# FoX attention: scores and value products by pairs of key tiles, with one statistics buffer

## What was changed

SS becomes one buffer of two banks, and ST has two buffers for each head. The value products of two key tiles are issued together, after the scores of the next two. The step "o" (reading O out) and the step "u" (the row sums) of a round come one tile and one tile later in the order.

```diff
-        SS = [P.ps(f"SS{q}", [128, 2, TB]) for q in two]
-        ST = [P.ps(f"ST{h}", [128, TB]) for h in two]
+        SS = P.ps("SS", [128, 2, TB])
+        ST = [[P.ps(f"ST{e}{h}", [128, TB]) for h in two] for e in two]
...
-                    if R > 0 and j == 0:
+                    if R > 0 and j == 1:
                         order.append(("o", R - 1, 0))
-                    if R > 0 and j == 2:
+                    if R > 0 and j == 3:
                         order.append(("u", R - 1, 0))
...
-            late = None
+            pair, ready = [], []
...
-                    if ns > 1:
-                        pe.wait_ge(s["m_rdy"], ns - 1)
+                    if ns > 0:
+                        pe.wait_ge(s["m_rdy"], ns)
                     for h in two:
-                        ins = M(SS[ns % 2][:, h, 0:w], Q2[p][h][:, t * 128:(t + 1) * 128], K2[p][h][:, c * TB:c * TB + w], start=True, stop=(c < Q))
+                        ins = M(SS[:, h, 0:w], Q2[p][h][:, t * 128:(t + 1) * 128], K2[p][h][:, c * TB:c * TB + w], start=True, stop=(c < Q))
...
                     for h in two:
-                        if nt > 0:
-                            pe.wait_ge(s["p_rdy"], 2 * nt - 1 + h)
-                        o, a, b = ST[h][:, lo:TB], slice(x * 128, (x + 1) * 128), slice(Q * TB + lo, (Q + 1) * TB)
+                        if nt > 1:
+                            pe.wait_ge(s["p_rdy"], 2 * nt - 3 + h)
+                        o, a, b = ST[nt % 2][h][:, lo:TB], slice(x * 128, (x + 1) * 128), slice(Q * TB + lo, (Q + 1) * TB)
...
                         ins.then_inc(s["t_rdy"], 1)
-                    if late is not None:
-                        values(*late)
-                    late = (R, x, nt)
+                    pair.append((R, x, nt))
                     nt += 1
+                    if len(pair) == 2:
+                        for tile in ready:
+                            values(*tile)
+                        ready, pair = pair, []
                 if k == "o" and R == NR - 1:
-                    values(*late)
+                    for tile in ready:
+                        values(*tile)
...
-                    V.tensor_reduce(nm[p][:, :, t, c:c + 1], SS[ns % 2][:, :, 0:width(t, c)], AX.X, ALU.max, negate=True).then_inc(s["m_rdy"], 1)
+                    V.tensor_reduce(nm[p][:, :, t, c:c + 1], SS[:, :, 0:width(t, c)], AX.X, ALU.max, negate=True).then_inc(s["m_rdy"], 1)
...
-                        A(prob[nt % NP][:, h, lo:TB], ST[h][:, lo:TB], ACT.Exp).then_inc(s["p_rdy"], 1)
+                        A(prob[nt % NP][:, h, lo:TB], ST[nt % 2][h][:, lo:TB], ACT.Exp).then_inc(s["p_rdy"], 1)
```

More of the change, by code:

```diff
@@ L1729, in _ @@
                             pe.wait_ge(a_in[b], 96)
-                    if ns > 1:
-                        pe.wait_ge(s["m_rdy"], ns - 1)
+                    if ns > 0:
+                        pe.wait_ge(s["m_rdy"], ns)
                     for h in two:
-                        ins = M(SS[ns % 2][:, h, 0:w], Q2[p][h][:, t * 128:(t + 1) * 128], K2[p][h][:, c * TB:c * TB + w], start=True, stop=(c < Q))
+                        ins = M(SS[:, h, 0:w], Q2[p][h][:, t * 128:(t + 1) * 128], K2[p][h][:, c * TB:c * TB + w], start=True, stop=(c < Q))
                         if c == Q:
-                            ins = M(SS[ns % 2][:, h, w - 128:w], identb[:], cmb[:], start=False, stop=True)
+                            ins = M(SS[:, h, w - 128:w], identb[:], cmb[:], start=False, stop=True)
                     ins.then_inc(s["s_rdy"], 1)
@@ L1758, in _ @@
                         if diag:
-                            ins = M(ST[h][:, lo:lo + 128], cmb[:], identb[:], start=False, stop=True)
+                            ins = M(ST[nt % 2][h][:, lo:lo + 128], cmb[:], identb[:], start=False, stop=True)
                         ins.then_inc(s["t_rdy"], 1)
-                    if late is not None:
-                        values(*late)
-                    late = (R, x, nt)
+                    pair.append((R, x, nt))
                     nt += 1
+                    if len(pair) == 2:
+                        for tile in ready:
+                            values(*tile)
+                        ready, pair = pair, []
                 if k == "o" and R == NR - 1:
-                    values(*late)
+                    for tile in ready:
+                        values(*tile)
                 if k == "u":
```

## The computation

```python
q = _rmsnorm(q, q_norm)
k = _rmsnorm(k, k_norm)
log_f = jax.nn.log_sigmoid((f_logit + b_f).astype(jnp.float32))
Ft = jnp.cumsum(log_f, axis=1).transpose(0, 2, 1)
...
def block(args):
    i, qi, Fi = args
    s = jnp.einsum("bqhd,bkhd->bhqk", qi, k, preferred_element_type=jnp.float32) * scale
    s = s + Fi[..., :, None] - Ft[:, :, None, :]
    qpos = i * FOX_BLOCK + jnp.arange(FOX_BLOCK)
    s = jnp.where(kpos[None, :] <= qpos[:, None], s, -jnp.inf)
    p = jax.nn.softmax(s, axis=-1)
    return jnp.einsum("bhqk,bkhd->bqhd", p.astype(v.dtype), v)
```

## Baseline

| | |
|---|---|
| median of 3 runs | 3008.51 us (3005.77 to 3010.51) |
| profiled execution, its own time | 3006.9 us |
| its span | 3005.1 us |
| PE busy | 2850.2 us (95%) |
| DVE busy | 1601.3 us (53%) |
| ACT busy | 1103.4 us (37%) |
| POOL busy | 1071.2 us (36%) |
| L1733 fx_SS matmuls, first and last start | 1033.9 and 2752.8 us |
| PE busy from 1030 to 1070 us | 31.27 of 40 us, granted clock 0.77 |
| PE busy from 1110 to 1150, 1150 to 1190, 1190 to 1230 us | 38.31, 39.75, 38.82 of 40 us, granted clock 1.00 |
| DVE busy in the same three | 32.98, 30.94, 33.06 of 40 us |

### Profiler output for the unedited kernel

The page is one execution under the profiler, slowest core; times in us unless marked ns, Lnnn a source line. Parts: engine busy times, 40 slices in busy tenths (PEclk is TensorE's granted clock), DMA queues, the critical chain, the costliest instruction groups (busy, mean ns, idle before and its releaser), DMA issues. The chain is left out here.

```text
span 3005.1 us, 67947 instructions
## 1 busy us (share of the span) xinstructions
PE 2850.2 (95%) x26454; PEld 2116.1 (70%) x26454; DVE 1601.3 (53%) x2372; ACT 1103.4 (37%) x2226; POOL 1071.2 (36%) x996
## 2 busy tenths in 40 slices
PE   7999989999999799989979999899999997998999
PEld 6878867777777554467768788677777775544777
DVE  5877732223222387767458777322333323877774
ACT  5124433333333234633151244333333332346331
POOL 5111122455555423632151111224555554246321
PEclk9999999999999899999989999999999998999999
DMA  6445443444444351266354455333444444412663
GB/s 206 156 139 174 156 113 97 117 120 126 129 128 131 118 140 40 86 200 206 116 192 157 141 171 164 110 93 114 130 128 132 128 130 123 134 41 85 203 206 113
DMA packets 443461, 405.17 MB, mean 135 GB/s; under 512 B 128808, under 2 KB 367784, under 8 KB 442888
## 3 DMA queue, kind: packets, MB, share of 16 engines
q1 hardware_dynamic: 378088, 368.07, 40.4%
q10 hardware_dynamic: 65056, 32.77, 4.1%
HBM read 261.47 MB, written 139.17 MB: 133 GB/s over the span
## 5 line engine op out<-in xcount | busy, mean ns | idle before, releaser
L147 PE MATMUL ch_acc<-h_hi,ch_w_hi 128*128 128x512 f32 x1968 | 786.8, 400 | 9.3 <-PEq L144 8.2
L153 PE MATMUL ch_acc<-h_hi,ch_w_lo 128*128 128x512 f32 x1968 | 793.6, 403 | 0.0
L151 PE MATMUL ch_acc<-h_lo,ch_w_hi 128*128 128x512 f32 x1968 | 789.4, 401 | 0.0
L151 PEld LDWEIGHTS ch_acc<-h_lo,ch_w_hi 128*128 128x128 f32 x1968 | 369.8, 188 | 87.8 <-issue 11.1
L147 PEld LDWEIGHTS ch_acc<-h_hi,ch_w_hi 128*128 128x128 f32 x1968 | 369.9, 188 | 84.9 <-issue 10.5
L153 PEld LDWEIGHTS ch_acc<-h_hi,ch_w_lo 128*128 128x128 f32 x1968 | 369.6, 188 | 79.5 <-issue 0.3
L115 POOL TENSOR_TENSOR ch_w_lo<-ch_raw,ch_w_hi 128x1024 fp32r<-128x1024 f32 x60 | 154.6, 2576 | 579.4 <-POOLq L114 579.4
L164 ACT COPY ch_stage<-ch_acc 128x512 f32<-128x512 f32 x232 | 136.0, 586 | 438.8 <-ACTq L163 438.7
L1910 ACT ACTIVATE fx_prob<-fx_ST 128x512 f32<-128x512 f32 (+3 forms) x320 | 154.1, 531 | 188.7 <-PE fx_ST L1757 96.0
L2165 PE MATMUL so_acc<-ea_wo_hi,so_m_hi 128*128 128x512 f32 x512 | 209.2, 409 | 7.1 <-POOL so_m_lo L2100 3.7
L962 POOL TENSOR_SCALAR rs_qx<-rs_qx,ch_room 128x256 f32<-128x256 f32 x112 | 103.8, 927 | 288.3 <-ACT rs_qr L1255 271.0
(11 more groups left out here) (296 smaller groups left out, 4826.0 us busy)
## 6 DMA issues: line engine op xcount, KB each, us to landing
projT<-ch_stage SPq DMA_DIRECT2D x248, 256.0 KB, 2.4
pj_xb<-x SPq DMA_DIRECT2D x64, 512.0 KB, 4.1
ch_raw<-w_in ACTq DMA_DIRECT2D x62, 512.0 KB, 5.4
so_stage<-x SPq DMA_DIRECT2D x64, 256.0 KB, 3.1
ch_room<-projT SPq DMA_DIRECT2D x16, 899.5 KB, 7.6
rs_qx<-projT SPq DMA_DIRECT2D x112, 128.0 KB, 3.3
ch_room<-rw SPq DMA_DIRECT2D x192, 64.0 KB, 2.5
rs_cs<-rope SPq DMA_DIRECT2D x48, 256.0 KB, 3.5
```

Source lines behind the costliest of these rows:

```text
L147: ins = M(acc, self.w_hi[q][:, k, 0:m], self.h_hi[:, k, cols], start=(k == 0), stop=False)
L151: M(acc, self.w_hi[q][:, k, 0:m], self.h_lo[:, k, cols], start=False, stop=False)
L153: ins = M(acc, self.w_lo[q][:, k, 0:m], self.h_hi[:, k, cols], start=False, stop=(k == KC - 1))
```

## Timing with the edit

New time over old: 1.0204, so slower.

The changed kernel takes 3070.38 us (3065.7 to 3078.19) against 3009.51 us in the same comparison: 1.0204 times as long, 95% interval 1.0184 to 1.0224, or 61 us more.

A forecast was written before the change was run, and what follows sets the result against it. The prediction took TensorE to bound the phase: 58 us of added waits for the single statistics buffer against 23 saved, 35 us net slower. It forecast 3042 us, 3017 to 3068 in 8 of 10 cases, with slower at 0.83.

The forecast's parts named there:

- Which engine sets the pace: Between 1110 and 1230 us TensorE bounds the phase, busy nearly the whole time, while the softmax work beside it keeps up.
- The gain of pairing: Entering and leaving the 64-column form once a pair, not once a tile, saves 0.23 us for each of 80 pairs: 18 us.
- The waits on the exponential: Score matmuls' waits for ScalarE's exponentials, 9.9 us in the layer and mostly hidden, give perhaps 5 us more saving.
- A single score tile between two statistics: With one score tile between statistics, TensorE loses about 0.55 us waiting for VectorE's reduction, some 23 times a layer: 14 us.
- Back-to-back statistics: About 19 times in a layer's first rounds, up to 1.45 us lost, partly hidden, so counted 0.8 each: 15 us.
- the sum: Over both layers, 58 us of added TensorE waits (29 a layer) against 23 saved: 35 us net slower.
- The other side: VectorE and transfers already hold early rounds, single gaps cost 0.3 us, savings win: about 2999 us; chance of faster 0.11.

## Looking back

### Why the forecast of slower was right, and its size and range wrong

The forecast was 35 us slower, at most 60; the change cost 61. The main cause of the loss is the single statistics buffer: TensorE can't begin a statistic (the matmuls from which VectorE takes the row maxima) before VectorE has reduced the last one. That buffer alone, put into the kernel before, cost 76 us (3084.27 against 3008.59 us). With pairing it costs about 90, if the 29 us that pairing gained with narrowed statistics hold here too, since the whole change cost 61. The cost has two parts: TensorE's waits, which the forecast had about right, and a lower granted clock that came with them, which it did not have.

- **Which engine sets the pace: right.** TensorE was busy for 225.6 of the phase's 242 us, and whatever held it or slowed it showed in the time.
- **The gain of pairing: right in kind, a little small.** It was taken as 18 us for fewer changes between 64-column and full-width matmuls and 5 for waits on the exponential. With narrowed statistics in two buffers, pairing was worth 29 us (2956.78 against 2985.44), all off TensorE's busy time. The forecast took 0.23 us a pair; a steady pair showed 0.33, because the first full-width matmul behind the 64-column form also costs 0.10 us more. One reading behind the 0.23 was loose: the 0.86 us was that of a row-sum product ahead of another, and the value product just before it took 0.91 (1132.57 to 1133.48 us in the kernel before). Two value products issued together still take 0.15 us less than two apart (1.87 against 2.02), as was said.
- **The waits on the exponential: right that they go, too small.** TensorE itself waited for it for 4.5 us a layer before (2.8 for scores, 1.7 for a value product), and no longer does: 9 us where 5 were taken.
- **A single score tile between two statistics: right where VectorE was free.** 0.55 us was forecast. In the steady round of the changed kernel, a statistic starts at 1200.62 us, when the last score matmul began at 1199.85 and its stride is 0.23: 0.54 us lost. A pair of tiles with two statistics takes 5.52 us there (1210.20 to 1215.72) where two tiles took 5.20. All statistics that do not directly follow another came to 14.8 us of waits in the first layer (2.9 before), two of them of 2.4 and 4.1 us, where the forecast had 14.
- **Back-to-back statistics: the right cause, and nearly the right wait.** They were put at 0.8 us each, 15 a layer. The waits ahead of them came to 19.2 us a layer where they were 3.1, or 0.85 more for each of the 19, and 0.15 of each wait is recorded as busy time: some 0.95 us each. A full wait is 1.47 (two in a row start 2.05 us apart where one needs 0.58), so part was hidden, as forecast. With 17 of them a layer left out of both kernels, the difference fell from 61 to 18 us, 1.3 us for each; more of that was busy time (13 us a layer, with the clock back near that of the kernel it is held against) than idle time (9 us).
- **The step that failed: the sum held waits alone, and put a slower clock at nothing.** TensorE's waits for the statistics buffer grew from 5.9 to 34.0 us a layer; with 0.15 us for each of the 25 new ones that is 32 us, 64 in both, against 58 forecast. But TensorE was also busy for 46.9 us of the phase at 1.2 GHz, where it was for 14.9 before, at a mean granted clock of 0.90 in place of 0.97. Matmuls take about twice as long there (0.43 us from one to the next in place of 0.23), so an estimate from these times, half of the 32 us more, is 16 us a layer, 32 in both, and this has no term in the forecast. Waits of 64 and a clock of 32, less 28 of busy time that pairing saves and 9 of waits on the exponential, are 59 of the 61 us; without the clock they are 27. The kernel before with one statistics buffer shows it without the pairing: the same 1048 matmuls recorded in the phase, busy for 241.5 us in place of 225.6, at 0.91 in place of 0.97.
- **The other side, that VectorE and the transfers already hold the first rounds, fell.** Those rounds went from 31.1, 26.0 and 37.7 us to 43.8, 34.0 and 44.5.

The Trainium skill, "TensorE: Matmul & The Clock Gate", section "A second HAM failure mode: psum-queue depth-cycling", tells of a kernel in which short idle times of TensorE between groups of matmuls made its clock go back and forth between the two levels. The trace agrees: waits of 1.48 and 1.32 us left TensorE busy for 2.15 of 4 us at a granted clock of 1.00, and the next 4 us were at 0.75.

What stays open: how exact the 32 us are, and how they divide between the kinds of wait. Filling the waits with matmuls whose result is not used brought the second and third rounds back to 1.00 and from 34.0 and 44.5 us to 30.2 and 42.6, so the clock does cost time; but the whole gained at most a few us (3064.57 against 3070.38, within the noise), as other rounds stayed slow or slowed. Nor was it separated how much of the 46 us that the single buffer costs without the back-to-back statistics (about 90 less 44) comes from VectorE being in another operation when a statistic is ready.

### What to carry to other kernels

Before giving a second buffer of one stage to another, list in the order of issue the work that lies between two uses of it, in the densest stretch and not only in the steady one: here the steady round lost 0.3 us a pair, and the three dense first rounds lost 27.4 us where the layer lost 29.6 in all. If the engine that waits is TensorE, add a term for the slower clock besides the waits; here it was, by estimate, half as large as they were (32 against 64 us). With the statistics buffer halved in width and kept double, and statistics over at most 256 keys, pairing gained 29 us; whether full statistics in half-width pieces would keep that gain wasn't tried.

### What was not expected of the hardware

- In the second and third rounds of the changed kernel TensorE's granted clock fell around waits of only 1.3 to 2.4 us. TensorE was busy for 85% of the phase (231.9 of 272 us). Before the change, with 93%, the clock was at 1.00 from 1065 to 1264 us.
- Adding matmuls did not make the kernel longer: with 86 more a layer, whose results are not used, it took 3064.57 us against 3070.38, as the clock of two rounds came back.
- The gain of issuing value products in pairs was 0.36 us a pair, where the two changes of matmul form that it saves were read as 0.23. In a steady pair 0.10 of the difference is the first full-width matmul behind the 64-column form.
